# Sixteen attention heads: probabilities turned in 32x32 blocks by VectorE and moved through HBM, instead of transposed by TensorE

## The chip, the core and the metric

The kernel runs on one core of a Trainium2 chip. The core has five engines, each with its own stream of instructions, which wait for each other through semaphores: TensorE (PE in the rows), VectorE (DVE), ScalarE (ACT), GpSimd (POOL) and SyncE (SP). SyncE does no arithmetic here. It issues all the DMA transfers, through its one queue, in the order of its program. SBUF is the memory on the core, with 128 partitions; PSUM, where TensorE writes, has eight banks of 128x512 words. The metric is the device time of one execution in microseconds (us), as a median of several.

## The reference, cut to what matters

A convolution layer comes first and an attention layer second, in float32, with 512 positions. The heads of the attention layer are all that the change touches: 16 heads, each with 128 plain and 64 rotary dimensions.

```python
proj = h @ w_in
c_q, z = jnp.split(proj, [Q_LORA_RANK], axis=-1)
q = jnp.einsum('bsr,rhd->bshd', rms_norm(c_q, q_norm_g), w_uq)
q_nope, q_rope = jnp.split(q, [QK_NOPE_DIM], axis=-1)
q_rope = apply_rope(q_rope, cos[:, :, None, :], sin[:, :, None, :])
o = causal_mla_attention(q_nope, q_rope, k_nope, k_rope, v)
    # for each block of 128 queries, with the keys up to its end:
    #   s = (q_nope . k_nope + q_rope . k_rope) * scale, masked
    #   p = softmax(s);  out = p . v
o = o.reshape(bsz, seq, N_HEADS * V_HEAD_DIM) * jax.nn.silu(z)
return o @ w_out
```

## The kernel before

**Products.** Every large product is made of three: each operand is a high part, rounded, and a low part, the rest. The high part is a copy by ScalarE, the low part a subtraction by VectorE (where the source lies in PSUM) or by GpSimd (for weights).

**A pair of heads.** Heads run in pairs. The weights of a pair are one bundle, which `load_bundle` fetches and ScalarE and GpSimd split in two parts of 1024 and 1536 columns. `project_pair` makes the rotary queries and the values of both heads, `project_head` the keys and queries of one. The rotary queries then go a way of their own: ScalarE copies them to `qr_raw` (L1009), four DMAs write them with their halves swapped to `qr_swap` (L557), GpSimd rotates with three instructions (L766 to L769), ScalarE and VectorE make the high and low parts (L1015, L1445), and two DMAs put the low part in its place (L571).

**One head.** `scores` makes four blocks of queries, with 512, 384, 256 and 128 keys. `mask_scores` adds the mask, writes to `prob` and takes the maximum (L1422), `neg_top` scales the maximum (L1427), ScalarE takes the exponentials with their sums (L1067), and `normalise` divides (L1434, L1438). `prob` is 128 queries by 1280 columns. `turn` transposes it with ten 128x128 transposes on TensorE into PSUM (L1845). ScalarE makes the high part `pt_hi` from there and VectorE the low part `pt_lo` (L1468). `attend`, the values product, runs one head behind, and `gate_head` multiplies its result by the gate.

**Order.** It is written by hand: each engine has a function `head(g, s)`, run by `heads_loop`. On TensorE an odd head is its scores, keys and queries of the next pair's first head, the values product of the head before, and the turn. An even head is its scores, the values product, keys and queries of the pair's second head, rotary queries and values of the next pair, and the turn. The output projection follows in 16 chunks of its weights; its first two (`final_chunk(0)` and `(1)`) stand ahead of the last values product.

## Time and profile before

| what | us |
|---|---|
| time, median of 3 runs | 856.87 (856.75 to 857.54) |
| time of the profiled execution | 856.09 |
| its span | 853.8 |
| TensorE busy | 837.0 (98%) |
| VectorE busy | 622.3 (73%) |
| GpSimd busy | 481.5 (56%) |
| ScalarE busy | 388.8 (46%) |

The DMA queue's transfers took 30.9% of what the 16 DMA engines could do in the span. The heads begin at 555.6 us and the first chunk of the output projection at 753.5. A row of a timeline gives the start in us from the beginning of the span, the duration in us, the engine, the line, the operation with its output and inputs, and how many like it follow. Brackets at its end give an idle time before it and what ended it. A row of a table by stage gives the stretch and its length, then the busy us of PE, of the weight loads, of DVE, ACT and POOL, each with its number of instructions.

### The profile page before, as it was taken

How to read it: one execution, taken by the hardware profiler on the slowest of the kernel's cores; microseconds unless marked ns; L12 is line 12 of the kernel's file. 1: busy time of each engine (PE TensorE's matmuls, PEld its weight loads, DVE VectorE, ACT ScalarE, POOL GpSimd, SP SyncE). 2: the span in 40 equal slices, each digit the busy share in tenths (PEclk: the TensorE clock that was granted, in tenths of full speed). 3: DMA queues.
4: the chain of work that ended last, by engine and by line, in shares of the span. 5: the costliest groups of instructions: out<-in, count | busy, mean ns of one | idle time of the engine just before them, and what ended most of it. 6: DMA issues, size and time to landing. Idle time of an engine off the chain costs nothing.

```text
span 853.8 us, 11814 instructions
## 1 busy us (share of the span) xinstructions
PE 837.0 (98%) x4062; PEld 696.3 (82%) x4062; DVE 622.3 (73%) x1097; ACT 388.8 (46%) x672; POOL 481.5 (56%) x271
## 2 busy tenths in 40 slices
PE   8999999998999999999999999999999999999996
PEld 7888888887888778888888788888888888887885
DVE  2799999999999969975522660187897778786217
ACT  4555444446653378521332442364565555564210
POOL 5768888888999564772454456234342342144530
PEclk9999999999999999999999999999999999999999
DMA  6333333220233224641333335123213230214312
GB/s 219 98 93 99 98 98 99 86 86 2 73 101 98 87 75 148 197 123 50 99 101 110 98 99 146 27 75 87 79 24 83 78 81 18 68 50 173 123 49 99
DMA packets 111495, 78.99 MB, mean 93 GB/s; under 512 B 14074, under 2 KB 98144, under 8 KB 111452
## 3 DMA queue, kind: packets, MB, share of 16 engines
q1 hardware_dynamic: 111452, 78.44, 30.9%
q8 instruction: 24, 0.39, 0.2%
q14 instruction: 19, 0.16, 0.1%
HBM read 71.87 MB, written 2.10 MB: 87 GB/s over the span
## 4 chain that ended last, share of the span: by engine, by line
PE 60%; DVE 32%; DMA 3%; issue 2%; POOL 1%; ACT 1%; SPq 0%; DVEq 0%; ACTq 0%; POOLq 0%
PE bank L1538 56%; DVE bank L1182 28%; PE bank L1845 2%; DMA w_raw<-in_a_w_in_dram 1%; PE bank L1834 1%; PE bank L1835 1%; DVE bank L1174 1%; POOL w_lo L623 1%; DMA w_raw<-in_b_w_out_dram 1%; ACT w_hi L795 1%; DMA w_raw<-in_kv_w_down_dram 0%; PE bank L1717 0%; DVE bank L1166 0%; DVE fg_lo L1490 0%; DMA qr_stack<-qr_lo 0%
## 5 line engine op out<-in xcount | busy, mean ns | idle before, releaser
L623 POOL TENSOR_TENSOR w_lo<-w_raw,w_hi 128x1024 fp32r<-128x1024 f32 x102 | 252.3, 2483 | 143.1 <-ACT w_hi L795 126.3
L1182 DVE SCALAR_TENSOR_TENSOR bank<-u,conv_w,bank 128x512 f32<-128x512 f32 x364 | 243.4, 753 | 0.5
L795 ACT ACTIVATE w_hi<-w_raw 128x1024 fp32r<-128x1024 f32 x102 | 106.3, 1054 | 107.9 <-PE bank L1538 59.0
L1538 PE MATMUL bank<-xt_hi,w_lo 128*128 128x512 f32 (+1 forms) x392 | 154.0, 393 | 0.0
L1538 PE MATMUL bank<-xt_hi,w_hi 128*128 128x512 f32 (+1 forms) x392 | 153.0, 390 | 0.0
L1538 PE MATMUL bank<-xt_lo,w_hi 128*128 128x512 f32 (+1 forms) x392 | 153.0, 390 | 0.0
L1538 PEld LDWEIGHTS bank<-xt_lo,w_hi 128*128 128x128 f32 x392 | 73.7, 188 | 17.3 <-issue 0.5
L1538 PEld LDWEIGHTS bank<-xt_hi,w_lo 128*128 128x128 f32 x392 | 73.7, 188 | 17.2 <-issue 0.5
L1538 PEld LDWEIGHTS bank<-xt_hi,w_hi 128*128 128x128 f32 x392 | 73.7, 188 | 16.9
L660 POOL TENSOR_TENSOR acc<-acc,tap_product 128x512 f32<-128x512 f32 x60 | 77.9, 1298 | 8.1 <-ACT tap_product L828 2.9
L748 POOL TENSOR_TENSOR bundle_lo<-bundle_raw,bundle_hi 128x1024 fp32r<-128x1024 f32 (+1 forms) x16 | 47.0, 2957 | 60.4 <-ACT bundle_hi L1002 60.4
L1538 PE MATMUL bank<-ht_hi,w_lo 128*128 128x512 f32 (+1 forms) x208 | 76.4, 367 | 0.0
L1538 PE MATMUL bank<-ht_hi,w_hi 128*128 128x512 f32 (+1 forms) x208 | 75.8, 365 | 0.0
L1538 PE MATMUL bank<-ht_lo,w_hi 128*128 128x512 f32 (+1 forms) x208 | 75.8, 365 | 0.0
L1067 ACT ACTIVATE prob<-prob,neg_top 128x512 f32<-128x512 f32 (+1 forms) x64 | 35.4, 555 | 43.1 <-DVE neg_top L1427 43.1
L828 ACT ACTIVATE tap_product<-u,conv_w 128x512 f32<-128x512 f32 x60 | 41.6, 717 | 25.8 <-POOL acc L660 25.8
L766 POOL TENSOR_TENSOR qr_raw<-qr_raw,cos 128x512 f32<-128x512 f32 x8 | 10.4, 1297 | 73.2 <-DMA qr_swap<-qr_raw 73.2
L1538 PE MATMUL bank<-w_hi,fg_lo 128*128 128x512 f32 x128 | 51.1, 399 | 0.2 <-DVE fg_lo L1490 0.2
L1538 PE MATMUL bank<-w_hi,g_lo 128*128 128x512 f32 x128 | 51.1, 399 | 0.1
L1538 PE MATMUL bank<-w_hi,fg_hi 128*128 128x512 f32 x128 | 50.6, 395 | 0.0
L1538 PE MATMUL bank<-w_hi,g_hi 128*128 128x512 f32 x128 | 50.6, 395 | 0.0
L1538 PE MATMUL bank<-w_lo,fg_hi 128*128 128x512 f32 x128 | 50.3, 393 | 0.0
(207 smaller groups left out, 1780.1 us busy)
## 6 DMA issues: line engine op xcount, KB each, us to landing
w_raw<-in_a_w_in_dram SPq DMA_DIRECT2D x48, 512.0 KB, 3.7
w_raw<-in_b_w_in_dram SPq DMA_DIRECT2D x20, 512.0 KB, 3.6
w_raw<-in_a_w_out_dram SPq DMA_DIRECT2D x16, 512.0 KB, 4.0
w_raw<-in_b_w_out_dram SPq DMA_DIRECT2D x16, 512.0 KB, 3.5
bundle_raw<-in_b_w_uq_dram SPq DMA_DIRECT2D x16, 256.0 KB, 3.8
x_in<-in_x_dram SPq DMA_DIRECT2D x4, 512.0 KB, 5.3
res<-in_x_dram SPq DMA_DIRECT2D x4, 512.0 KB, 4.9
bundle_raw<-in_kv_w_uk_dram SPq DMA_DIRECT2D x8, 256.0 KB, 3.0
```

What stands on the lines that cost most here:

```text
L623: nc.gpsimd.tensor_tensor(w_lo[slot][:], w_raw[raw][:], w_hi[slot][:].bitcast(F32), ALU.subtract).then_inc(w_lo_ready, 1)
L660: nc.gpsimd.tensor_tensor(acc[:, t, :], acc[:, t, :], tap_product[n % 2][:], ALU.add).then_inc(product_added, 1)
L748: nc.gpsimd.tensor_tensor(bundle_lo[slot][part][:], bundle_raw[:, lo:hi], bundle_hi[slot][part][:].bitcast(F32), ALU.subtract).then_inc(bu ...
L766: nc.gpsimd.tensor_tensor(qr_raw[:], qr_raw[:], cos[:], ALU.mult).then_inc(rope_step, 1)
L795: nc.scalar.activation(w_hi[slot][:], w_raw[raw][:], ACT.Copy).then_inc(w_hi_ready, 1)
L828: nc.scalar.activation(tap_product[n % 2][:], u[:, t, k:k + SEQ], ACT.Copy, scale=tap).then_inc(product_ready, 1)
L1067: nc.scalar.activation(block_, block_, ACT.Exp, bias=neg_top[:, b:b + 1], scale=SM_SCALE, accum_out=denom[:, b:b + 1]).then_inc(exp_done, 1)
L1174: nc.vector.tensor_scalar(inner[:], u[:, t, 0:SEQ], conv_w[:, column:column + 1], vec[:, V_CONVB + t:V_CONVB + t + 1], ALU.mult, ALU.add). ...
L1182: nc.vector.scalar_tensor_tensor(out=inner[:] if k < TAPS - 1 else acc[:, t, :], in0=u[:, t, k:k + SEQ], scalar=conv_w[:, column:column + ...
L1538: last = nc.tensor.matmul(out_ap, a, b, start=(start and n == 0 and m == 0), stop=(stop and n == len(parts) - 1 and m == 2))
L1834: nc.tensor.matmul(bank[score_bank[i]][:, 0:n], stack[:, cut], kr_lo[:, 0:n], start=False, stop=False)
L1845: last = nc.tensor.transpose(bank[to_bank][:, first + k * P:first + (k + 1) * P], prob[:, (prob_at[b] + k) * P:(prob_at[b] + k + 1) * P], ...
```

## The change

- Keys, mask, scores and `prob` are laid out in pieces of 32, so that turning each 32x32 block of `prob` in place leaves its transpose up to an exchange of whole blocks. `turn_quads` is this turn, one VectorE instruction of 1280 columns.
- The exchange of blocks is done by DMA. `keep_prob` writes `prob` (640 KB) to HBM, to one of two scratches by parity; `move_prob` reads it back with four DMAs of 160 KB each into `prob_moved`, where convolution weights had been.
- ScalarE makes `pt_hi` and GpSimd `pt_lo` from `prob_moved`. VectorE has no part in it.
- There is one `prob`. `mask_scores` waits until that of the head before is in HBM.
- `neg_top` and the division of `normalise` are TENSOR_TENSOR instead of TENSOR_SCALAR, with the constant tile `minus_scale` and a spread `inv_denom`.
- The values product stands two heads behind the scores instead of one. Rotary queries and values of the next pair are projected apart, the one in the even head and the other in the odd.
- Banks are assigned anew. All scores of a head wait once for the masks of the head before.
- The third chunk of the output projection also stands ahead of the last values product. The loads of chunks 2 and 3 stand behind `move_prob` of head 14, that of chunk 4 behind `move_prob` of head 15.

```diff
-        score_bank = (0, 3, 1, 0)
-        turn_groups = ((3, ((3, 0),), 1), (1, ((1, 0),), 3), (2, ((2, 0), (0, 3 * P)), 4))
-        prob = at("prob", reg_xt, 8 * TILE + BUNDLE, [P, 10 * P])
+        score_place = ((0, 0), (3, 0), (1, 0), (1, 2 * P))
+        prob = at("prob", reg_xt, 8 * TILE + BUNDLE, [P, QUADS * LINE])
+        prob_moved = at("prob_moved", conv_w_at, 0, [P, QUADS * LINE])
+        prob_kept = [nc.dram_tensor(f"prob_kept{i}", [P, QUADS * LINE], F32).ap() for i in range(2)]
...
-        PROJ_BANK = (7, 5, 6, 7, 5, 5, 6)
-        PROJ_BANK_FIRST = (7, 5, 6, 7, 4, 5, 6)
+        PROJ_BANK = (7, 5, 6, 2, 7, 5, 6)
+        PROJ_BANK_FIRST = (7, 5, 6, 4, 7, 5, 6)
...
+            def keep_prob(h, parity):
+                sp.wait_ge(prob_turned, h + 1)
+                wait(sp, prob_landed, 16 * QUADS * (h - 1))
+                sp.dma_start(prob_kept[parity], prob[:]).then_inc(prob_written, 16)
+            def move_prob(h, parity):
+                sp.wait_ge(prob_written, 16 * (h + 1))
+                wait(sp, pt_hi_ready, RT * h)
+                wait(sp, pt_lo_ready, RT * h)
+                kept = prob_kept[parity].rearrange("(p j) (m n) -> j m p n", p=QUADS, m=QUADS)
+                for m in range(QUADS):
+                    sp.dma_start(prob_moved[QUAD * m:QUAD * (m + 1), :].rearrange("j (p n) -> j p n", p=QUADS),
+                                 kept[:, m]).then_inc(prob_landed, 16)
+            def even_head(p, slot):
+                if p > 0:
+                    move_prob(2 * p - 1, 1)
+                if p + 1 < PAIRS:
+                    swap_rotary(p + 1)
+                keep_prob(2 * p, 0)
+            def odd_head(p, slot):
+                move_prob(2 * p, 0)
+                if p == PAIRS - 1:
+                    load_output(FIN0, 2, w_out_b)
+                    load_output(FIN0, 3, w_out_b)
+                if p + 1 < PAIRS:
+                    move_rotary_lo(p + 1, 1 - slot)
+                keep_prob(2 * p + 1, 1)
+                if p + 3 < PAIRS:
+                    load_bundle(p + 3)
+                if p == PAIRS - 2:
+                    sp.wait_ge(proj_done, 6 * (PAIRS - 1))
+                    load_output(FIN0, 0, w_out_b)
+                    load_output(FIN0, 1, w_out_b)
...
+            move_prob(N_HEADS - 1, 1)
+            for n in range(SLOTS - 1, CT):
+                if n >= SLOTS:
+                    load_output(FIN0, n, w_out_b)
                 if n == SLOTS - 1:
...
+            def transposed_lo(h):
+                for i, b in enumerate(score_order):
+                    pool.wait_ge(pt_hi_ready, RT * h + i + 1)
+                    nc.gpsimd.tensor_tensor(turned_block(pt_lo, b), moved_block(b), turned_block(pt_hi, b).bitcast(F32),
+                                            ALU.subtract).then_inc(pt_lo_ready, 1)
+            def final_split_lo(n):
+                split_lo(FIN0 + n, (FIN0 + n) % 2, (FIN0 + n) % SLOTS)
+            def even_head(p, slot):
+                if not known(p) or p + 1 < PAIRS:
+                    rotate(p + 1)
+                else:
+                    pool.wait_ge(proj_done, 6 * PAIRS)
+                    final_split_lo(0)
...
+            def odd_head(p, slot):
+                if not known(p) or p > 0:
+                    transposed_lo(2 * p - 1)
+                if not known(p) or p + 2 < PAIRS:
                     for part in range(2):
-                        split_bundle_lo(2 * i + e + 2, e, part)
-            rotate(PAIRS - 1)
-            pool.wait_ge(proj_done, 7 * PAIRS)
-            for k in range(CT):
-                c = FIN0 + k
-                split_lo(c, c % 2, c % SLOTS)
+                        split_bundle_lo(p + 2, slot, part)
+                elif p == PAIRS - 1:
+                    final_split_lo(1)
+                transposed_lo(2 * p)
...
+                act.wait_ge(prob_landed, 16 * QUADS * (h + 1))
+                wait(act, pv_done, h)
+                for b in score_order:
+                    nc.scalar.activation(turned_block(pt_hi, b), moved_block(b), ACT.Copy).then_inc(pt_hi_ready, 1)
...
+            def even_head(p, slot):
+                exps(2 * p)
+                if not known(p) or p + 1 < PAIRS:
+                    keep_rotary(p + 1)
+                for n in range(2):
+                    keep_head(p, 1, n)
+                if known(p) and p == PAIRS - 1:
+                    final_split(0)
+            def odd_head(p, slot):
+                more, splits = not known(p) or p + 1 < PAIRS, not known(p) or p + 2 < PAIRS
+                if not known(p) or p > 0:
+                    transposed_hi(2 * p - 1)
+                if more:
+                    rotary_hi(p + 1, 1 - slot)
+                else:
                     final_split(1)
-                    final_hi(2)
-                    final_hi(3)
-                if s % 2 == 1:
-                    p = 2 * g + (s + 1) // 2
-                    if not isinstance(p, int) or p < PAIRS:
-                        rotary_hi(p, ((s + 1) // 2) % 2)
-                        keep_head(p, 0)
-                    transposed_hi(h)
-                    if not isinstance(p, int) or p < PAIRS - 1:
-                        for part in range(2):
-                            split_bundle_hi(p + 1, ((s + 1) // 2 + 1) % 2, part)
+                if splits:
+                    split_bundle_hi(p + 2, slot, 0)
+                exps(2 * p + 1)
+                if more:
+                    for n in range(2):
+                        keep_head(p + 1, 0, n)
                 else:
-                    keep_head(2 * g + s // 2, 1)
-                    if isinstance(h, int) and h == N_HEADS - 2:
-                        final_split(0)
-                    p = 2 * g + s // 2 + 1
-                    if not isinstance(p, int) or p < PAIRS:
-                        keep_rotary(p)
-                        keep_values(p, (s // 2 + 1) % 2)
-                    transposed_hi(h)
-                    if isinstance(h, int) and h == N_HEADS - 2:
-                        final_hi(0)
-                        final_hi(1)
-            heads_loop(act, head)
-            for n in range(CT):
-                if n > 1:
-                    final_split(n)
+                    for k in range(4):
+                        final_hi(k)
+                if splits:
+                    split_bundle_hi(p + 2, slot, 1)
+                transposed_hi(2 * p)
+                if more:
+                    for half in range(2):
+                        keep_values(p + 1, 1 - slot, half)
...
+                wait(dve, prob_written, 16 * h)
                 for i, b in enumerate(score_order):
                     n = (b + 1) * P
-                    dve.wait_ge(scores_done, RT * h + i + 1)
+                    dve.wait_ge(scores_done, RT * h + (i + 1 if i < 2 else RT))
                     nc.vector.memset(waited[:, b:b + 1], 0.0)
-                    nc.vector.tensor_tensor_reduce(prob[:, prob_at[b] * P:prob_at[b] * P + n], bank[score_bank[i]][:, 0:n],
-                                                   mask[:, SEQ - n:SEQ], 1.0, MAX_START, ALU.add, ALU.max,
-                                                   top[:, b:b + 1]).then_inc(masked, 1)
+                    nc.vector.tensor_tensor_reduce(prob_block(b), quads_first(score_bank(i, n)),
+                                                   quads_first(mask[:])[:, :, P - n // QUADS:], 1.0, MAX_START,
+                                                   ALU.add, ALU.max, top[:, b:b + 1]).then_inc(masked, 1)
                     if i % 2 == 1:
                         dve.wait_ge(masked, RT * h + i + 1)
-                        nc.vector.tensor_scalar(neg_top[:, b:b + 2], top[:, b:b + 2], -SM_SCALE, None, ALU.mult
+                        nc.vector.tensor_tensor(neg_top[:, b:b + 2], top[:, b:b + 2], minus_scale[:, 0:2], ALU.mult
                                                 ).then_inc(neg_top_ready, 1)
             def normalise(h):
@@ -1434,9 +1544,12 @@
                     nc.vector.reciprocal(inv_denom[:, pair], denom[:, pair]).then_inc(inv_ready, 1)
                     dve.wait_ge(inv_ready, 2 * h + half + 1)
                     for b in blocks:
-                        block_ = prob[:, prob_at[b] * P:(prob_at[b] + b + 1) * P]
-                        nc.vector.tensor_scalar(block_, block_, inv_denom[:, b:b + 1], None, ALU.mult
-                                                ).then_inc(prob_ready, 1)
+                        spread = inv_denom[:, b:b + 1].unsqueeze(2).broadcast_to([P, QUADS, QUAD * (b + 1)])
+                        nc.vector.tensor_tensor(prob_block(b), prob_block(b), spread, ALU.mult).then_inc(prob_ready, 1)
+            def turn_quads(h):
+                dve.wait_ge(prob_ready, RT * (h + 1))
+                nc.vector.transpose(prob[:], prob[:]).then_inc(prob_turned, 1)
...
+            def even_head(p, slot):
+                mask_scores(2 * p)
+                normalise(2 * p)
+                turn_quads(2 * p)
+                head_lo(p, 1)
+                if not known(p) or p > 0:
+                    gate_head(2 * p - 2)
+            def odd_head(p, slot):
+                more = not known(p) or p + 1 < PAIRS
+                if more:
+                    rotary_lo(p + 1, 1 - slot)
+                mask_scores(2 * p + 1)
+                normalise(2 * p + 1)
+                if more:
+                    head_lo(p + 1, 0)
+                turn_quads(2 * p + 1)
+                if not known(p) or p > 0:
+                    gate_head(2 * p - 1)
+                if more:
+                    for half in range(2):
+                        value_lo(p + 1, 1 - slot, half)
...
+            def even_head(p, slot):
+                scores(2 * p, p, 0, slot)
+                if not known(p) or p + 1 < PAIRS:
+                    project_rotary(p + 1, 1 - slot)
+                project_head(p, 1, FIRST if known(p) and p == 0 else slot)
+                if not known(p) or p > 0:
+                    attend(2 * p - 2, 0, 1 - slot)
+            def odd_head(p, slot):
+                more = not known(p) or p + 1 < PAIRS
+                scores(2 * p + 1, p, 1, slot)
+                if more:
+                    project_head(p + 1, 0, 1 - slot)
+                if not known(p) or p > 0:
+                    attend(2 * p - 1, 1, 1 - slot)
+                if more:
+                    project_values(p + 1, 1 - slot)
...
+            final_chunk(0)
             final_chunk(1)
-            attend(N_HEADS - 1, (N_HEADS - 1) % 2, ((N_HEADS - 1) // 2) % 2)
-            final_rest(2)
+            attend(N_HEADS - 2, 0, last_slot)
+            final_chunk(2)
+            attend(N_HEADS - 1, 1, last_slot)
+            final_rest(3)
```

VectorE in the middle of a pair, before: the low parts of one head's keys and queries, a gate, and the low parts of the transposed probabilities.

```order
L1457 ISA
L1458 TENSOR_TENSOR k_lo_140<-bank,k_hi_138 128x512
L1457 REGISTER_ALU
L1458 TENSOR_TENSOR q_lo_144<-bank,q_hi_142 128x512
L1475 ISA
L1475 TENSOR_TENSOR gate<-bank,gate 128x512
L1468 TENSOR_TENSOR pt_lo<-bank,pt_hi 128x4x128
L1468 TENSOR_TENSOR pt_lo<-bank,pt_hi 128x2x128
L1468 TENSOR_TENSOR pt_lo<-bank,pt_hi 128x3x128
L1468 TENSOR_TENSOR pt_lo<-bank,pt_hi 128x128
```

The same place in the changed kernel, from the division of the odd head on.

```order
L1548 TENSOR_TENSOR prob<-prob,inv_denom 128x4x128
L1548 TENSOR_TENSOR prob<-prob,inv_denom 128x4x96
L1544 RECIPROCAL inv_denom<-denom 128x2
L1545 REGISTER_ALU
L1548 TENSOR_TENSOR prob<-prob,inv_denom 128x4x64
L1548 TENSOR_TENSOR prob<-prob,inv_denom 128x4x32
L1569 ISA
L1573 TENSOR_TENSOR k_lo_141<-bank,k_hi_139 128x4x4x32
L1569 REGISTER_ALU
L1573 TENSOR_TENSOR q_lo_145<-bank,q_hi_143 128x512
L1551 ISA
L1552 STREAM_TRANSPOSE prob<-prob 128x1280
```

The four `pt_lo` are gone from VectorE, and the block turn stands behind keys and queries of the next pair.

SyncE before: the swap, the two moves of the rotary low part, and the loads of a bundle.

```order
L557 DMA qr_swap<-qr_raw 32x512 x4
L569 ISA
L571 DMA qr_stack_0_153<-qr_lo 64x512
L571 DMA qr_stack_1_154<-qr_lo 64x512
L111 ISA
L543 ISA
L543 DMA bundle_raw<-in_kv_w_uk_dram 128x2x256
L543 DMA bundle_raw<-in_kv_w_uv_dram 128x2x256
L548 ISA
L548 DMA bundle_raw<-in_b_w_uq_dram 128x4x128
L550 ISA
L550 DMA bundle_raw<-in_b_w_uq_dram 128x4x64
```

SyncE in the changed kernel, from the write of an odd head's probabilities to the rotary moves of the next pair.

```order
L624 DMA prob_kept<-prob 128x1280
L589 DMA bundle_raw<-in_kv_w_uk_dram 128x2x256
L589 DMA bundle_raw<-in_kv_w_uv_dram 128x2x256
L594 DMA bundle_raw<-in_b_w_uq_dram 128x4x128
L596 DMA bundle_raw<-in_b_w_uq_dram 128x4x64
L594 DMA bundle_raw<-in_b_w_uq_dram 128x4x128
L596 DMA bundle_raw<-in_b_w_uq_dram 128x4x64
L633 DMA prob_moved<-prob_kept 32x4x320 x4
L603 DMA qr_swap<-qr_raw 32x512 x4
L624 DMA prob_kept<-prob 128x1280
L633 DMA prob_moved<-prob_kept 32x4x320 x4
L617 DMA qr_stack_0_154<-qr_lo 64x512
```

The swap now stands behind a whole bundle and the four reads of the odd head's probabilities.

GpSimd before: a rotation, then the split of a bundle.

```order
L766 TENSOR_TENSOR qr_raw<-qr_raw,cos 128x512
L767 TENSOR_TENSOR qr_swap<-qr_swap,sin 128x512
L768 ISA
L769 TENSOR_TENSOR qr_raw<-qr_raw,qr_swap 128x512
L747 ISA
L748 TENSOR_TENSOR bundle_lo_0_160<-bundle_raw,bundle_hi_0_156 128x1024
L747 REGISTER_ALU
L748 TENSOR_TENSOR bundle_lo_1_161<-bundle_raw,bundle_hi_1_157 128x1536
```

GpSimd in the changed kernel, from a place just behind a rotation.

```order
L859 REGISTER_ALU
L860 TENSOR_TENSOR pt_lo<-prob_moved,pt_hi 128x4x128
L859 REGISTER_ALU
L860 TENSOR_TENSOR pt_lo<-prob_moved,pt_hi 128x3x128
L859 REGISTER_ALU
L860 TENSOR_TENSOR pt_lo<-prob_moved,pt_hi 128x2x128
L859 REGISTER_ALU
L860 TENSOR_TENSOR pt_lo<-prob_moved,pt_hi 128x128
L828 ISA
L829 TENSOR_TENSOR bundle_lo_0_163<-bundle_raw,bundle_hi_0_159 128x1024
L828 REGISTER_ALU
L829 TENSOR_TENSOR bundle_lo_1_164<-bundle_raw,bundle_hi_1_160 128x1536
```

Four low parts of probabilities stand between the rotation and the split of the bundle, and four more come behind it.

## Rows read from the trace of the kernel before

**Rows 1.** Busy us by stage and engine (instructions), granted clock, DMA share, GB/s.

```profile
556.00:580.00 24.00, 23.05 (x139) 20.21 (x139) 19.75 (x61) 15.59 (x35) 9.01 (x5) 1.00 0.31 78
593.70:726.70 133.00, 133.00 (x782) 117.62 (x781) 108.77 (x291) 75.56 (x177) 48.55 (x25) 1.00 0.23 59
```

**Rows 2.** Timeline of TensorE, one pair: start us, us, engine, line, operation.

```profile
646.79 0.47 PE L1538 MATMUL bank<-k_hi,q_lo 128*128 128x512 f32 x1
...
650.18 0.44 PE L1538 MATMUL bank<-ckv_hi,bundle_lo 128*128 128x512 f32 x1
...
654.42 0.40 PE L1538 MATMUL bank<-pt_hi,v_lo 128*128 128x512 f32 x1
...
656.29 1.28 PE L1845 MATMUL bank<-ident,prob 128*128 128x128 f32 x10
657.32 0.48 PE L1538 MATMUL bank<-k_hi,q_lo 128*128 128x512 f32 x1
...
673.35 0.47 PE L1538 MATMUL bank<-k_hi,q_lo 128*128 128x512 f32 x1
```

**Rows 3.** Timelines of VectorE and ScalarE: softmax of one head.

```profile
738.85 0.69 DVE L1422 CUSTOM_DVE_ANT_0 prob<-bank,mask 128x512 f32<-128x512 f32 x1
...
742.93 0.16 DVE L1434 RECIPROCAL inv_denom<-denom 128x2 f32<-128x2 f32 x1
743.12 0.81 DVE L1438 TENSOR_SCALAR prob<-prob,inv_denom 128x512 f32<-128x512 f32 x2
...
740.26 0.72 ACT L1067 ACTIVATE prob<-prob,neg_top 128x512 f32<-128x512 f32 x1 [2.23 <-DVE neg_top L1427]
...
741.59 0.49 ACT L1067 ACTIVATE prob<-prob,neg_top 128x256 f32<-128x256 f32 x1
...
742.37 0.18 ACT L1067 ACTIVATION_READ_ACCUMULATOR prob<-prob,neg_top 128x1 f32 x1
```

**Rows 4.** Timelines of ScalarE, GpSimd and VectorE: the rotary work.

```profile
669.77 0.60 ACT L1009 ACTIVATE qr_raw<-bank 128x512 f32<-128x512 f32 x1 [2.28 <-PE bank L1538]
...
674.29 1.29 POOL L766 TENSOR_TENSOR qr_raw<-qr_raw,cos 128x512 f32<-128x512 f32 x1 [8.88 <-DMA qr_swap<-qr_raw]
...
540.09 1.28 ACT L1015 ACTIVATE qr_stack<-qr_raw 64x512 fp32r<-64x512 f32 x2 [16.54 <-POOL qr_raw L769]
...
561.75 0.60 ACT L1009 ACTIVATE qr_raw<-bank 128x512 f32<-128x512 f32 x1
...
568.65 1.30 POOL L766 TENSOR_TENSOR qr_raw<-qr_raw,cos 128x512 f32<-128x512 f32 x1 [9.31 <-DMA qr_swap<-qr_raw]
...
540.82 1.41 DVE L1445 TENSOR_TENSOR qr_lo<-qr_raw,qr_stack 64x512 fp32r<-64x512 f32 x2 [35.69 <-ACT qr_stack L1015]
```

**Rows 5.** Timeline of VectorE: low parts of keys and queries.

```profile
654.83 0.69 DVE L1458 TENSOR_TENSOR k_lo<-bank,k_hi 128x512 fp32r<-128x512 f32 x1
655.43 0.68 DVE L1458 TENSOR_TENSOR q_lo<-bank,q_hi 128x512 fp32r<-128x512 f32 x1
```

**Rows 6.** DMA issues (KB, us to landing); one stretch by stage.

```profile
out_dram<-res SPq DMA_DIRECT2D x8, 256.0 KB, 2.1
...
ln_rows_b<-in_ln_b_dram SPq DMA_DIRECT2D x1, 512.0 KB, 5.6
...
562.00:565.00 3.00, 3.00 (x28) 3.00 (x27) 1.22 (x3) 1.32 (x3) 0.00 (x0) 1.00 1.10 297
```

**Rows 7.** Timelines of GpSimd, VectorE; line 1427, ns min/median/max.

```profile
754.97 2.45 POOL L623 TENSOR_TENSOR w_lo<-w_raw,w_hi 128x1024 fp32r<-128x1024 f32 x1 [4.34 <-ACT w_hi L795]
...
755.67 2.29 DVE L1490 TENSOR_TENSOR fg_lo<-gate,fg_hi 128x512 fp32r<-128x512 f32 x1
...
L1427 DVE TENSOR_SCALAR neg_top<-top x32: 168/777/2871, 558.4 to 752.2; 128x2 f32<-128x2 f32 x32
```

**Rows 8.** Chain that ended last: start us, us, what.

```profile
767.89 0.34 SPq L592
...
779.33 67.44 PE bank L1538 x288
```

286 lines of the change are left out of this document (121 added, 165 removed).

## The prediction

> **What bounds the kernel now.** The first view is the busy time of each engine in the stretch in which the sixteen heads run steadily: TensorE is busy in all of its 133.0 us at a granted clock of 1.00, VectorE in 108.8, ScalarE in 75.6, GpSimd in 48.6 [rows 1]. So the heads last as long as TensorE's own instructions. The second is TensorE's timeline of one pair of heads [rows 2]. A pair begins with its odd scores at 646.79 and the next does at 673.35, so it lasts 26.56 us. Scores take 3.39 (to 650.18), the keys and queries of one head 4.24 (to 654.42), a values product 1.87 (to 656.29), and the ten transposes of a head's probabilities 1.03 (to 657.32). Two turns are the only TensorE work that the change takes away, so a pair without them would last 26.56 - 2.06 = 24.5 us. That is the mark against which everything added must be held: a chain of the other engines and the DMA queue that needs more than 24.5 us for one pair becomes the bound.
>
> **The sum's base.** The profiled run took 856.1 us, 2.3 more than its span of 853.8; the median is 856.9, so the two can be used alike. Sixteen turns of 1.03 are 16.5 us. The 24.00 - 23.05 = 1.0 us in which TensorE is idle at the start of the heads [rows 1] go too. If TensorE never waited afterwards, the run would take 856.1 - 16.5 - 1.0 = 838.6. What remains is to count its new waits.
>
> **The new chain, step by step.** There is one buffer of probabilities, `prob`. In the new code `mask_scores(h)` first waits until `prob` of head h-1 has been written to HBM. So each head's softmax, block turn and HBM write come one after the other, and the rotary work hangs between the even and the odd head: ScalarE copies `qr_raw` only behind the four exponentials of the even head, and VectorE makes the low parts of the rotated queries (`rotary_lo`) ahead of the odd head's mask. Followed once round a pair, from "the odd head's `prob` is in HBM" to the same point a pair later:
> (a) masks of the two large blocks and their maximum, up to the first exponential: 740.26 - 738.85 = 1.41 [rows 3].
> (b) four exponentials: 742.37 + 0.18 - 740.26 = 2.29 [rows 3].
> (c) copy of `qr_raw`, 0.60, then the four swap DMAs until GpSimd can rotate: 674.29 - 670.37 = 3.92 on an empty queue [rows 4]. Together 4.5.
> (d) GpSimd's three rotation instructions of 512 columns, each like the first, 1.29 [rows 4]: 3.9.
> (e) ScalarE's two high parts and VectorE's two low parts: 540.82 + 1.41 - 540.09 = 2.14 [rows 4].
> (f) the odd head's masks (1.41), the first two exponentials (741.59 - 740.26 = 1.33 [rows 3]) and the normalisation. The change makes its TENSOR_SCALAR, of which 512 and 384 columns take 0.81 together [rows 3], a TENSOR_TENSOR. Two of these started 0.60 apart at 512 columns [rows 5], so 1280 columns (1.50), an end of 0.08 and two reciprocals, 743.12 - 742.93 = 0.19 each [rows 3], come to 2.0; the third and fourth exponential may hold them up by 0.1. Together 4.8.
> (g) the low parts of the next pair's first keys and queries, written ahead of the turn: 2 x 0.60, and 0.08 until the last has ended, 1.3 [rows 5].
> (h) the 32x32 block turn of 1280 columns. No row shows one. At the pace of a TENSOR_TENSOR it takes 0.60 x 1280/512 = 1.5. The bounds are 1.2 (the pace of TENSOR_SCALAR, 0.81 x 1280/896) and 3.0 (half the pace of a TENSOR_TENSOR). I take 1.5.
> (i) the write of 640 KB to HBM. A write of 256 KB lands after 2.1 us, and a full queue moves 297 GB/s [rows 6], so the other 384 KB add 1.3: 3.4, with a semaphore 3.5. The bounds are 2.1 and 5.6 (the slowest 512 KB load, queued behind another) [rows 6].
> The sum is 1.4 + 2.3 + 4.5 + 3.9 + 2.1 + 4.8 + 1.3 + 1.5 + 3.5 = 25.3 us. This is already 0.8 more than TensorE's 24.5.
>
> A page of the Trainium skill speaks on (h): "Vector Engine (DVE) Microarchitecture Reference", section 3.8, says that the transposing front end sustains one element per cycle and lane. An estimate from that and the 0.96 GHz of "VectorE: DVE Perf Modes", Specifications, is 1.3 us, and the chain would be 25.1.
>
> **What collides with it.** VectorE's instructions with two SBUF sources wait for a GpSimd instruction that is under way. The low part of the gated output asked at 755.67 while GpSimd ran from 754.97 to 757.42, and took 2.29 us [rows 7] where 512 columns take 0.68 [rows 5]; `neg_top`, two columns, takes anything from 0.17 to 2.87 us, 0.78 at the median [rows 7]. The change answers by making `neg_top` and the normalisation TENSOR_TENSOR, but both sources are still SBUF tiles, like those of the low part at 755.67. I take it that this doesn't help. It also puts 1280 columns of low parts per head on GpSimd, some 3.3 us at the 1.29 of 512 columns [rows 4]. GpSimd starts those of the odd head before right behind the rotation, then the bundle's first part (2.4). VectorE's two `rotary_lo` and the odd head's first `neg_top` fall into just this stretch. The first meets the rest of a 1.3 us instruction (0.6), the second one of 1.0, `neg_top` one of 2.4: 4.0 us at worst, 2.4 where `neg_top` gets in ahead of the bundle. I take 4.0, since the three low-part instructions, held up themselves, end just as `neg_top` comes. So a middle pair lasts 25.3 + 4.0 = 29.3, and TensorE waits 4.8 in it, mostly ahead of the scores.
>
> **The rest of the waits.** Five middle pairs: 5 x 4.8 = 24.0. The first pair has no values products (3.7 less work) but nearly the same chain, 27 us: 27 - 20.8 = 6.2. The seventh pair has no bundle split, 27: 2.5. The last pair has 14.8 us of TensorE work (2 x 3.4 + 4.2 + 2 x 1.9). Its softmaxes begin when head 13 is in HBM, 5.0 after the scores of head 14 have begun; to the end of the turn 6.4, the write 3.5, the softmax of head 15 again 6.4, then a gate and a low part before the output projection may begin: some 23, and 24.5 with GpSimd's share: 9.7. Then the end. Before, SyncE waited for the last values product, issued two loads of 512 KB and then the fifth chunk of the output weights; from 767.89 to the first product of that chunk at 779.33 are 11.4 us [rows 8], and chunks 2 and 3 filled them. Now chunk 2 stands ahead of the last values product, only chunk 3 (5.6) is left behind it, and 5.8 us are bare. Ahead of chunk 2 TensorE waits another 1.5 for GpSimd, which has `pt_lo` of head 14 to do first.
> All waits: 24.0 + 6.2 + 2.5 + 9.7 + 5.8 + 1.5 = 49.7. The forecast is 838.6 + 49.7 = **888.3 us**, 4% slower.
>
> At nothing I cost: the two-heads-later values product (the transposed probabilities land some 4 us after the write, a half-pair before they are used; without that cover each pair would wait for the 3.3 us of GpSimd), the strided keys of the score matmuls (the 4.8 us of waiting hide up to that; the nearest rows show no strided operand), ScalarE reading the turned blocks from SBUF instead of PSUM (0.6 for 512 columns either way, and not on the chain), and SyncE's ten more DMAs a pair (10 x 0.6 = 6 us of issue in 29).
>
> The Trainium skill, "VectorE: DVE Perf Modes", Rules for kernel authors, has TensorE do a 128x128 transpose where a PSUM destination is acceptable. It speaks against this change: 1.03 us of TensorE a head [rows 2] are exchanged for (h) and (i), 5.0 us of the new chain.
>
> **Rivals.**
> 1. The port doesn't hold up TENSOR_TENSOR forms. For it: `neg_top` was a TENSOR_SCALAR, the normalisation too. Against it: 755.67 [rows 7]. The chain is then 25.3: the middle pairs wait 0.8 each (4.0), the first 4.5, the seventh 0.8, the last 8.2, the end 7.3. That is 24.8, and 863 us: also slower.
> 2. Faster than before: no collisions, a write that lands in 2.1 and a turn of 1.2, the lower bounds. The chain is 25.3 - 1.4 - 0.3 = 23.6, below TensorE's 24.5, and only the first pair (2.8), the last (8.2 less twice 1.7, 4.8) and the end (7.3) wait: 853.5. It decides at waits of 17.5 us in all, where the turns' gain is used up.
> 3. The queue is slower than an empty one. Load of the bundle, moved probabilities and swap stand behind each other on SyncE. After a bundle the swap took 568.65 - 562.35 = 6.3 instead of 3.9 [rows 4], and a strided GpSimd operand (runs of 32) may cost half as much again. Either adds 2.4 us to seven pairs: 905.
> 4. That the change doesn't do what it says is out: no transpose of `prob` is left on TensorE.
>
> **How the numbers follow.** Forecast 0.55, rival 1 0.15, rival 3 0.20, rival 2 0.10. The write at its lower bound takes 1.4 from each of seven pairs (878), the turn at its upper bound adds 1.5 (899), and 1.6 less collision in five or six pairs gives 879. The range 860 to 908 leaves out rival 2 and the worst of rival 3. A measurement tells 0.2% (1.7 us) from no change. Faster: rival 2, 0.10. Same: 0.02, from between rivals 1 and 2. Slower: 0.88.
>
> **What would show it.** Pairs of about 29 us on TensorE, idle ahead of the scores, put down to VectorE's `k_lo`, `q_lo`; VectorE's masks waiting for the DMA of `prob`; `neg_top` still above 0.7 us on average; a keep write landing in 3.4 us; a turn of 1.5; 5 to 6 us idle ahead of the fifth output chunk. The prediction is wrong where `neg_top` is short (rival 1), where the masks don't wait for the DMA (rival 2), or where TensorE's granted clock falls in its new pauses, which no row lets me price.

## The result, and the profile after

The changed kernel takes 897.91 us (median of 4 runs, 896.53 to 898.76), against 856.81 (856.34 to 857.54): a ratio of 1.047, with a 95% interval of 1.045 to 1.049. The forecast was 888.3, with a range of 860 to 908. The profiled execution took 896.5, with a span of 894.7.

The table by stage, of the changed kernel: stretch and length, busy us of TensorE, of its weight loads, of VectorE, ScalarE and GpSimd, granted clock, DMA share, GB/s. The stretches are the first pair of heads, three middle pairs, the last stage of head 15, and the end from the fifth output chunk on.

```profile
551.60:579.09 27.49, 22.27 (x115) 19.08 (x113) 18.60 (x50) 14.23 (x29) 11.29 (x7) 0.91 0.40 115
...
608.91:639.17 30.26, 26.48 (x136) 22.92 (x137) 20.74 (x53) 14.76 (x36) 17.20 (x14) 0.94 0.55 148
639.17:669.07 29.90, 26.45 (x136) 23.00 (x137) 20.44 (x53) 14.76 (x36) 17.23 (x14) 0.94 0.55 149
669.07:698.66 29.59, 24.93 (x137) 21.47 (x137) 20.74 (x53) 14.76 (x36) 17.22 (x14) 1.00 0.55 151
...
768.71:781.72 13.01, 6.87 (x32) 6.14 (x33) 9.51 (x25) 8.96 (x23) 8.00 (x8) 0.77 0.62 200
...
817.60:894.70 77.10, 70.13 (x288) 56.14 (x288) 33.17 (x47) 12.68 (x14) 28.17 (x15) 0.94 0.28 96
```

TensorE no longer fills its time [rows 1], and no other engine does either: VectorE is busy for 20 of 30 us, GpSimd for 17. What sets the pair is a ring of waits. The granted clock has come below 1.00, which it was throughout the heads before.

VectorE, ScalarE, GpSimd and SyncE in one pair of the changed kernel, in order of time.

```profile
644.37 0.69 DVE L1532 CUSTOM_DVE_ANT_0 prob<-bank,mask 128x512 f32<-128x512 f32 x1
...
649.49 1.51 DVE L1552 STREAM_TRANSPOSE prob<-prob 128x1280 f32<-128x1280 f32 x1
...
658.28 2.52 DVE L1558 TENSOR_TENSOR qr_lo<-qr_raw,qr_stack 64x512 fp32r<-64x512 f32 x2 [5.51 <-ACT qr_stack L1121]
...
660.94 0.69 DVE L1532 CUSTOM_DVE_ANT_0 prob<-bank,mask 128x512 f32<-128x512 f32 x1
...
662.16 2.00 DVE L1537 TENSOR_TENSOR neg_top<-top,minus_scale 128x2 f32<-128x2 f32 x1
...
667.65 0.68 DVE L1573 TENSOR_TENSOR k_lo<-bank,k_hi 128x512 fp32r<-128x512 f32 x1
...
668.85 1.50 DVE L1552 STREAM_TRANSPOSE prob<-prob 128x1280 f32<-128x1280 f32 x1
...
673.49 0.06 DVE L1531 MEMSET waited<- 128x1 f32 x1 [1.37 <-DMA prob_kept<-prob]
```

```profile
645.91 0.73 ACT L1170 ACTIVATE prob<-prob,neg_top 128x512 f32<-128x512 f32 x1 [4.58 <-DVE neg_top L1537]
...
648.11 0.57 ACT L1115 ACTIVATE qr_raw<-bank 128x512 f32<-128x512 f32 x1
...
657.62 1.28 ACT L1121 ACTIVATE qr_stack<-qr_raw 64x512 fp32r<-64x512 f32 x2 [3.21 <-POOL qr_raw L850]
```

```profile
642.48 3.38 POOL L860 TENSOR_TENSOR pt_lo<-prob_moved,pt_hi 128x512 fp32r<-128x512 f32 x4
653.69 1.29 POOL L847 TENSOR_TENSOR qr_raw<-qr_raw,cos 128x512 f32<-128x512 f32 x1 [7.83 <-DMA qr_swap<-qr_raw]
...
657.54 4.25 POOL L860 TENSOR_TENSOR pt_lo<-prob_moved,pt_hi 128x512 fp32r<-128x512 f32 x4
661.76 2.38 POOL L829 TENSOR_TENSOR bundle_lo<-bundle_raw,bundle_hi 128x1024 fp32r<-128x1024 f32 x1
```

```profile
645.94 1.99 SPq L633 DMA_DIRECT2D prob_moved<-prob_kept  x4
648.71 2.45 SPq L603 DMA_DIRECT2D qr_swap<-qr_raw  x4
```

Here the predicted ring can be followed once round, from mask to mask. It lasts from 644.32, where VectorE starts the short instruction just ahead of the mask, to the same one at 673.49, 29.17 us. The other middle pairs last up to 31.1. Its terms beside the forecast:

| term | forecast | measured |
|---|---|---|
| (a) masks, up to the exponentials | 1.4 | 1.6 |
| (b) four exponentials | 2.3 | 2.2 |
| (c) copy and swap | 4.5 | 5.6 (648.11 to 653.69) |
| (d) rotation | 3.9 | 3.9 |
| (e) high and low parts, and collision | 2.1 + 1.6 | 3.2 (657.62 to 660.86) |
| (f) odd softmax, and collision | 4.8 + 2.4 | 6.8 (660.86 to 667.65) |
| (g) low parts of keys and queries | 1.3 | 1.2 |
| (h), (i) block turn and write | 1.5 + 3.5 | 4.6 (668.85 to 673.49) |

TensorE's idle times of that pair, and those at the end.

```profile
661.93 0.49 PE L1641 MATMUL bank<-pt_hi,v_lo 128*128 128x512 f32 x1 [1.98 <-POOL pt_lo L860]
669.07 0.49 PE L1641 MATMUL bank<-k_hi,q_lo 128*128 128x512 f32 x1 [0.59 <-DVE q_lo L1573]
...
781.72 0.77 PE L1641 MATMUL bank<-w_hi,fg_lo 128*128 128x512 f32 x1 [6.15 <-DVE fg_lo L1591]
798.41 0.48 PE L1641 MATMUL bank<-w_hi,fg_lo 128*128 128x512 f32 x1 [1.47 <-DVE fg_lo L1591]
...
817.60 0.77 PE L1641 MATMUL bank<-w_hi,fg_lo 128*128 128x512 f32 x1 [5.86 <-DVE fg_lo L1591]
```

The first row is new: TensorE waits for GpSimd's `pt_lo` ahead of a values product. The forecast had this at nothing, and had put the waits ahead of the scores. In the pair shown, more than half of TensorE's idle time is this one wait.

### The profile page after: what moved, and what is told of

The parts are those of the page before. It is cut to its first block, busy times and chain, and to the rows that moved or that the text cites. A ratio compares the mean times of both kernels' runs of the same rounds, so it can differ in the third digit from the quotient of the medians.

```text
span 894.7 us, 11422 instructions
## 1 busy us (share of the span) xinstructions
PE 839.2 (94%) x3902; PEld 695.3 (78%) x3902; DVE 618.5 (69%) x1050; ACT 386.7 (43%) x672; POOL 542.2 (61%) x335
## 4 chain that ended last, share of the span: by engine, by line
PE 40%; DVE 36%; DMA 6%; POOL 6%; issue 6%; ACT 3%; SPq 3%; DVEq 0%; POOLq 0%; ACTq 0%
PE bank L1641 38%; DVE bank L1288 27%; DMA qr_swap<-qr_raw 2%; POOL pt_lo L860 2%; SPq L603 1%; DVE neg_top L1537 1%; ACT prob L1170 1%; DVE prob L1548 1%; DMA prob_kept<-prob 1%; POOL qr_raw L847 1%; DVE bank L1280 1%; DVE prob L1552 1%; POOL qr_swap L848 1%; DMA x_in<-in_x_dram 1%; POOL w_lo L704 1%
## 5 line engine op out<-in xcount | busy, mean ns | idle before, releaser
L860 POOL TENSOR_TENSOR pt_lo<-prob_moved,pt_hi 128x512 fp32r<-128x512 f32 (+1 forms) x64 | 62.3, 1004 | 21.7 <-ACT pt_hi L1177 21.7
L1558 DVE TENSOR_TENSOR qr_lo<-qr_raw,qr_stack 64x512 fp32r<-64x512 f32 x16 | 17.6, 1102 | 74.5 <-ACT qr_stack L1121 74.2
L1641 PE MATMUL bank<-w_hi,fg_lo 128*128 128x512 f32 x128 | 53.3, 416 | 13.5 <-DVE fg_lo L1591 13.5
L933 ACT ACTIVATE tap_product<-u,conv_w 128x512 f32<-128x512 f32 x60 | 41.7, 717 | 25.7 <-POOL acc L741 25.7
L1641 PE MATMUL bank<-w_lo,fg_hi 128*128 128x512 f32 x128 | 52.2, 408 | 0.0
```

Source lines behind the costliest of these rows:

```text
L860: nc.gpsimd.tensor_tensor(turned_block(pt_lo, b), moved_block(b), turned_block(pt_hi, b).bitcast(F32), ALU.subtract).then_inc(pt_lo_ready, 1)
L933: nc.scalar.activation(tap_product[n % 2][:], u[:, t, k:k + SEQ], ACT.Copy, scale=tap).then_inc(product_ready, 1)
L1558: nc.vector.tensor_tensor(qr_lo[rows, :], qr_raw[rows, :], qr_stack[slot][e][rows, :].bitcast(F32), ALU.subtract).then_inc(qr_split, 1)
L1641: last = nc.tensor.matmul(out_ap, a, b, start=(start and n == 0 and m == 0), stop=(stop and n == len(parts) - 1 and m == 2))
```

## The experiments

All times are medians beside runs of the kernel before (857 us) in the same session. TensorE's first work came up to 4.5 us later in some profiled executions than in others (10.72 to 15.20 us after the span's start, by the landing of the input). So the last column gives the profiled time from the first score to the end, which is free of that, but comes from one execution; for the changed kernel it is 894.7 - 551.6 = 343.1. By the intervals, "two buffers" and "TENSOR_SCALAR" are not told apart from the changed kernel, nor "clock kept" from "turn first".

| kernel | us | ratio to before (95%) | score to end |
|---|---|---|---|
| changed | 897.9 | 1.047 (1.045 to 1.049) | 343.1 |
| turn first | 901.4 | 1.050 (1.049 to 1.052) | 346.7 |
| rotary early | 885.0 | 1.031 (1.029 to 1.034) | 330.3 |
| two buffers | 895.7 | 1.045 (1.043 to 1.047) | 340.0 |
| TENSOR_SCALAR | 897.7 | 1.046 (1.043 to 1.048) | 341.5 |
| swap first | 893.8 | 1.043 (1.041 to 1.045) | 338.6 |
| two buffers, swap first | 887.1 | 1.034 (1.032 to 1.036) | 330.9 |
| low parts on VectorE | 894.6 | 1.043 (1.041 to 1.045) | 338.6 |
| load early | 891.6 | 1.041 (1.039 to 1.044) | 332.5 |
| neg_top by ScalarE | 889.9 | 1.038 (1.035 to 1.041) | 333.3 |
| clock kept | 898.6 | 1.049 (1.047 to 1.051) | 339.1 (342.2 with the transposes ahead of the first score) |
| four edits | 862.2 | 1.006 (1.004 to 1.009) | 307.2 |
| nine edits | 888.0 | 1.034 (1.031 to 1.037) | 338.1 |

**Turn first.** VectorE, odd head:

```diff
+                turn_quads(2 * p + 1)
                 if more:
                     head_lo(p + 1, 0)
-                turn_quads(2 * p + 1)
```

> The changed kernel with one thing moved: in the odd head VectorE does the block turn ahead of the low parts of the next pair's first keys and queries (1.20 us in the changed kernel's trace), so the write to HBM starts 1.2 us earlier and the next scores 1.5 us later. Theory A (the ring through the one buffer prob, VectorE, ScalarE, GpSimd and the DMA queue sets the pair, 29.9 us): the pairs shorten by 1.2 us each, since the next mask waits for the write and not for its scores; six or seven pairs, 7 to 8 us, about 890. Rival B (TensorE is held by GpSimd's pt_lo ahead of the values product, 2.0 to 3.4 us a pair, and by the low parts ahead of the scores): the low parts come later, so the time stays at 898 or rises by up to 10.

Measured 3.5 more, where theory A had 7 less. Rival B's range holds it, though TensorE's waits for `pt_lo` became shorter here (at most 1.2 us in the middle pairs) and those ahead of the even scores longer (3.6 to 4.9 us). The low parts come later, and what of that is the clock's is asked under "Clock kept".

**Rotary early.** ScalarE and SyncE, even head:

```diff
-                exps(2 * p)
                 if not known(p) or p + 1 < PAIRS:
                     keep_rotary(p + 1)
+                exps(2 * p)
...
-                if p > 0:
-                    move_prob(2 * p - 1, 1)
                 if p + 1 < PAIRS:
                     swap_rotary(p + 1)
+                if p > 0:
+                    move_prob(2 * p - 1, 1)
```

> The changed kernel with ScalarE's copy of qr_raw ahead of the even head's exponentials instead of behind them, and SyncE's swap ahead of the four reads of the odd head's probabilities. Theory A (ring): the swap starts up to 2.2 us earlier in a pair (the four exponentials), so the seven pairs lose some 2 us each: about 884. Rival B (TensorE held by GpSimd's pt_lo): the reads of the probabilities come 2.5 us later, pt_lo with them; nothing gained, 898 or more. Rival C (the swap is slow for what else is in the queue, not for when it starts): less than 1 us a pair, above 892.

12.9 less, where theory A had 14 and the rivals 6 or less. TensorE and ScalarE of this kernel, one pair:

```profile
635.12 0.49 PE L1641 MATMUL bank<-k_hi,q_lo 128*128 128x512 f32 x1 [1.18 <-DVE q_lo L1573]
648.44 0.49 PE L1641 MATMUL bank<-k_hi,q_lo 128*128 128x512 f32 x1 [1.05 <-DVE q_lo L1573]
662.88 0.49 PE L1641 MATMUL bank<-k_hi,q_lo 128*128 128x512 f32 x1 [2.05 <-DVE q_lo L1573]
```

```profile
641.48 0.60 ACT L1115 ACTIVATE qr_raw<-bank 128x512 f32<-128x512 f32 x1 [4.20 <-PE bank L1641]
```

A pair now lasts 27.8 (635.12 to 662.88), and the copy waits for TensorE: scores, rotary queries, swap, rotation, odd softmax, low parts, scores again are a ring too, without `prob`'s write in it.

**Two buffers, swap first, and both.** `prob` gets a second buffer, the odd heads' one in four lines 2048 words apart (`prob_moved` and some other tiles move for it), and `mask_scores(h)` waits for the write of head h-2. "Swap first" is SyncE's half of the diff above.

```diff
-                wait(dve, prob_written, 16 * h)
+                wait(dve, prob_written, 16 * (h - 1))
```

> The changed kernel with two buffers of probabilities, by parity, so that a mask waits only for the write of two heads before. The odd one lies in four lines 2048 words apart, so its instructions have strided operands. Theory A (ring): the write to HBM (3.9 us with its issue) leaves the ring of a pair, but VectorE's turn, gate and low parts of the values still stand ahead of the next even mask, so it can start only some 2 us earlier: pairs of 27.9, and with the last pair about 882. Rival B (the write is covered by other waits): no change, 898. Rival D (the strided line costs VectorE more than the write did): above 898.

> The changed kernel with one thing moved: SyncE issues the four DMAs of the swap ahead of the four reads of the odd head's probabilities. In the changed kernel the swap was issued 0.6 us after ScalarE's copy of the even head, right behind the reads. New theory G (two rings of nearly the same length: the first through the one buffer prob, the second through GpSimd: odd exponentials, bundle_hi, bundle_lo, pt_lo of the even head, then SyncE's reads, which wait for that pt_lo, and behind them the swap): this cuts the second ring alone, and the first still holds the pair, so at most 0.7 us a pair is gained: 893 to 898. Theory A (only the ring through prob): the same here. Rival H (only the ring through GpSimd and SyncE): 2 us a pair, about 884.

> Two buffers of probabilities and the swap ahead of the reads, both together. With two buffers alone the time was 895.7, 2 below the changed kernel. Theory G: each of the two edits alone gains next to nothing, both together some 2 us in each of the pairs, since mask, exponentials and copy of the even head start at 642.0 instead of 644.3 in the trace with two buffers: about 882. Theory A: no more than two buffers alone, 895. Rival H: what the swap ahead gives alone.

Two buffers alone gave 2.2, not 16, and by the intervals perhaps nothing: theory A missed, and rival B was near. Theory G was then formed from its trace:

```profile
642.34 3.39 POOL L861 TENSOR_TENSOR pt_lo<-prob_moved,pt_hi 128x512 fp32r<-128x512 f32 x4
645.89 0.58 ACT L1116 ACTIVATE qr_raw<-bank 128x512 f32<-128x512 f32 x1
645.82 2.26 SPq L634 DMA_DIRECT2D prob_moved<-prob_kept  x4
648.12 2.45 SPq L604 DMA_DIRECT2D qr_swap<-qr_raw  x4
```

ScalarE's copy comes at 645.89, 2.2 us earlier than in the changed kernel. But GpSimd's `pt_lo` of the even head ended only at 645.73, SyncE's four reads followed, and the swap behind them came at 648.12, nearly as late as before. Swap first gave 4.1, inside G's bound, and both gave 10.8 where the two alone add up to 6.3 (from the first score: 12.2 against 3.1 + 4.5). The five middle pairs together, 150.6 us in the changed kernel, last 151.3, 146.4 and 140.7. More than the sum is what two rings side by side do. G's size was too high, 882 expected and 887 measured.

Swap first is no pure test of the second ring, as it shortens the first one too:

```profile
647.54 0.57 ACT L1115 ACTIVATE qr_raw<-bank 128x512 f32<-128x512 f32 x1
652.11 1.29 POOL L847 TENSOR_TENSOR qr_raw<-qr_raw,cos 128x512 f32<-128x512 f32 x1 [6.82 <-DMA qr_swap<-qr_raw]
```

From the copy to the rotation are 4.6 us here, in four of the five middle pairs, where the changed kernel needs 5.6 to 7.0. That alone could be the whole gain of this edit. What shows the second ring is the run with two buffers, in which the middle pairs gained nothing, beside the run with both.

**TENSOR_SCALAR.** `neg_top` and the division as in the kernel before:

```diff
-                        nc.vector.tensor_tensor(neg_top[:, b:b + 2], top[:, b:b + 2], minus_scale[:, 0:2], ALU.mult
+                        nc.vector.tensor_scalar(neg_top[:, b:b + 2], top[:, b:b + 2], -SM_SCALE, None, ALU.mult
```

> The changed kernel with neg_top and the normalisation as TENSOR_SCALAR again. My step (the form does not help against GpSimd): the neg_top that meets the bundle's low part takes 2.0 us in a pair as before, and the normalisation of the large blocks takes 0.8 instead of 1.16, some 0.5 a head in the ring: 1 us a pair, 890. Rival F (TENSOR_TENSOR is held up less by GpSimd than TENSOR_SCALAR): neg_top and the four TENSOR_SCALAR take at least 1 us a pair more, 905 or above.

No change in time: neither the 890 that was expected nor rival F's 905. VectorE's and GpSimd's rows of this kernel:

```profile
666.86 2.00 DVE L1537 TENSOR_SCALAR neg_top<-top 128x2 f32<-128x2 f32 x1
...
670.54 0.82 DVE L1547 TENSOR_SCALAR prob<-prob,inv_denom 128x512 f32<-128x512 f32 x2
```

```profile
666.46 2.38 POOL L829 TENSOR_TENSOR bundle_lo<-bundle_raw,bundle_hi 128x1024 fp32r<-128x1024 f32 x1
```

Either form takes 2.00 us and ends when GpSimd's instruction ends (668.86 and 668.84; in the changed kernel 664.16 and 664.14). The large blocks' division is 0.34 shorter a head, but 1.6 us from the first score on is all that came of it. TensorE's waits for `pt_lo` were 3.3 to 4.4 us in four of the five middle pairs, so the ring through GpSimd may have held the pairs; this run does not show it.

**Low parts on VectorE.** The odd head's `pt_lo`:

```diff
 VectorE, odd head
+                    transposed_lo_odd(2 * p - 1)
                 if more:
                     rotary_lo(p + 1, 1 - slot)
 GpSimd, odd head
-                    transposed_lo(2 * p - 1)
```

> The changed kernel with the four low parts of the odd head's probabilities on VectorE, ahead of the low parts of the rotated queries, where it is idle for 5.5 us, instead of on GpSimd behind the rotation (4.25 us there). Collision theory: the two qr_lo meet nothing any more (2.52 us in a pair become 1.4) and neg_top meets less of the bundle's first part (2.0 us become 1.3 or less): both rings lose 1.5 to 2 us, 884 to 888. Rival (VectorE's own four instructions now wait for the rotation on GpSimd, and push everything behind them): 898 or more. Rival B' (TensorE's wait of 2.0 to 3.4 us for pt_lo ahead of the values product is part of the bound): that wait goes too, 880 or below.

3.3 less, a third of the least that was expected. The two `qr_lo` took 1.40, as the theory said, and `neg_top` 1.44 where it had 1.3 or less. But the pauses of TensorE ahead of the even scores grew, and its clock fell:

```profile
640.86 0.79 PE L1648 MATMUL bank<-k_hi,q_lo 128*128 128x512 f32 x1 [2.61 <-DVE q_lo L1578]
```

```profile
640.86:650.00 9.14, 9.14 (x34) 8.07 (x34) 6.98 (x22) 4.45 (x14) 6.62 (x5) 0.66 0.70 219
```

Scores and rotary queries took 9.1 us at a granted clock of 0.66 (1.2 GHz for most of the stretch), and the copy `qr_raw` behind them had to wait for them. The chain that ended last goes through TensorE there. In the changed kernel the same products take 6.2 at 1.00:

```profile
639.17:645.36 6.19, 6.19 (x33) 5.46 (x34) 4.10 (x9) 2.15 (x6) 6.19 (x4) 1.00 0.52 179
```

No run keeps the clock up with this edit, so how much of the missing gain is the clock's stays open.

**Clock kept.** The kernel with the turn first, and on TensorE:

```diff
+                if e == 0:
+                    for _ in range(30):
+                        nc.tensor.transpose(bank[0][:, 0:P], ident[:], ident[:])
                 pe.wait_ge(proj_lo_ready, 6 * p + 2 + 4 * e)
```

> The kernel with the block turn ahead of the low parts (901.4), and TensorE's pauses ahead of the even scores filled with 30 transposes into a bank that the scores then overwrite. They compute nothing that is used. In that kernel such a pause was 3.6 us and TensorE then needed 7.8 us from the first score to the last product of the rotary queries, at a granted clock of 0.78, where the changed kernel needed 6.2 at 1.00; ScalarE's copy qr_raw waited 1.0 us for them. Theory K (this half clock is why that kernel did not gain): with the pauses filled the clock stays at 1.00, the products take 6.2, and the pair loses some 1 us: 893 to 896. Rival L (the clock does not matter, GpSimd's ring holds the pair): 901. Rival M (30 transposes take longer than the pause): above 901.

898.6, 2.8 less than with the turn first by the medians, though work was added. By the ratios to the runs beside each it is 1.4, and the intervals overlap; from the last work ahead of the heads to the end it is 342.2 against 346.7. Table by stage, first the kernel with the turn first, then this one, from the first even score until the rotary queries are done:

```profile
644.09:652.00 7.91, 7.91 (x34) 7.08 (x35) 5.91 (x24) 3.05 (x11) 5.08 (x5) 0.78 0.78 230
```

```profile
643.32:651.00 7.68, 7.68 (x39) 6.66 (x40) 6.45 (x23) 3.54 (x11) 5.21 (x5) 1.00 0.77 235
```

The copy came 7.9 us after the first score in the one (651.97) and 6.4 in the other (649.70). So the low clock does delay the copy, but it is at most a small part of the miss of "turn first". The middle pairs last 30.3 us on the mean with the turn first, 30.1 with the clock kept, and 30.1 in the changed kernel, where theory A had 1.2 less. The 30 transposes ahead of head 0 fill no pause and take 3.2 us (553.06 to 556.25), so the clock may be worth somewhat more outside the middle pairs. Some 7 us of what was expected stay missing in this kernel too. The ring through GpSimd, which that edit does not shorten, would explain them, but that was not tried with the turn first.

**neg_top by ScalarE.**

```diff
-                        nc.vector.tensor_tensor(neg_top[:, b:b + 2], top[:, b:b + 2], minus_scale[:, 0:2], ALU.mult
+                        nc.scalar.activation(neg_top[:, b - 1:b + 1], top[:, b - 1:b + 1], ACT.Copy, scale=-SM_SCALE
```

> The changed kernel with neg_top (two columns) made by ScalarE, right ahead of the exponentials, instead of by VectorE. In the changed kernel's middle pairs the one of the odd head took 2.0 us while GpSimd split the bundle, and 0.16 where GpSimd was idle. Theory (collision of VectorE and GpSimd, an item of 2.0 us a pair in every ring through the odd softmax): 1.5 us a pair less, since ScalarE needs some 0.3 itself; with the first and the last pair 9 to 12 us, about 887. Rival I (the wait only moves to VectorE's next instruction with two SBUF sources, the normalisation): no gain, 897. Rival J (neg_top is long because of a hand-over between instructions and not because of GpSimd): ScalarE's takes as long, no gain.

8.0 less (9.8 from the first score), with ScalarE's instruction at 0.20:

```profile
661.51 0.20 ACT L1170 ACTIVATE neg_top<-top 128x2 f32<-128x2 f32 x1 [2.16 <-DVE top L1535]
```

The wait did not move to the division: that took 1.16, as before, which is against rival I, and ScalarE's 0.20 is against rival J. The 8.0 are what it gives to take `neg_top` out of its collisions with GpSimd, 2.0 us in the odd head of a middle pair and 0.3 to 0.6 in the even one.

**Load early.** SyncE, behind the last reads:

```diff
+            load_output(FIN0, SLOTS, w_out_b)
             for n in range(SLOTS - 1, CT):
-                if n >= SLOTS:
+                if n > SLOTS:
                     load_output(FIN0, n, w_out_b)
```

> The changed kernel with one load moved: SyncE loads the fifth chunk of the output weights right behind the reads of the last head's probabilities, ahead of its wait for the last values product and the two loads for the layer norm. In the changed kernel TensorE was idle 5.86 us ahead of this chunk, and from its first product to the end took 77.1 us at a granted clock of 0.94, against 74.5 at full clock before. Theory: the wait goes, and with it the time at half clock behind it: 5.9 + 2.6 = 8.5 us less, 889.4. Rival (the chunk then waits for its split on ScalarE and GpSimd, which stand behind the last head's pt): half of the wait stays, 894.

6.3 less. In the profiled executions the end, from the first output chunk on, takes 888.9 - 784.7 = 104.2 instead of 894.7 - 781.7 = 113.0, which is 8.8 less, and TensorE no longer waits ahead of the fifth chunk. The chunk's first product, and the stretch from it to the end:

```profile
814.09 0.40 PE L1642 MATMUL bank<-w_hi,fg_lo 128*128 128x512 f32 x1
...
814.09:888.90 74.81, 67.61 (x289) 53.82 (x287) 34.59 (x46) 14.68 (x17) 28.95 (x15) 0.99 0.30 103
```

5.9 of the 8.8 are the wait, and 2.3 the lower clock behind it (77.1 at 0.94 became 74.8 at 0.99), where 5.9 + 2.6 were expected.

**Four edits.** Rotary early, load early, `neg_top` by ScalarE, and the first four gated outputs split ahead of head 15's softmax:

```diff
 ScalarE, odd head of the last pair
+                if not more:
+                    act.wait_ge(proj_done, 6 * PAIRS)
+                    for k in range(4):
+                        final_hi(k)
                 exps(2 * p + 1)
```

> The changed kernel with four edits: ScalarE's rotary copy and SyncE's swap early (alone 885.0), the fifth chunk's load early (alone 891.6), neg_top by ScalarE, and the high and low parts of the first four gated outputs ahead of the last head's softmax instead of behind it (TensorE was idle 6.15 us ahead of the first chunk of the output projection). Theory: they lie in different places and add up: 12.8 + 8.7 + about 9 + about 5 = 35, so 863, with pairs of 26; still slower than the kernel before (856.8), since TensorE alone needs 24.5 and the ring does not fall below it. Rival: rings that run in parallel take half of it, 875.

862.2, as expected, with pairs of 26.0 (619.11 to 645.09). That the gains add up fits edits which lie in different places, as the theory says; the fourth was not run alone, so its 5 us are an estimate. It is still 0.6% slower than the kernel before.

**Nine edits.** Five more moves on top, of which the first two are:

```diff
 VectorE, even head
+                head_lo(p, 1)
                 turn_quads(2 * p)
-                head_lo(p, 1)
 ScalarE, odd head
+                if more:
+                    rotary_hi(p + 1, 1 - slot)
                 if not known(p) or p > 0:
                     transposed_hi(2 * p - 1)
```

> The kernel with four edits (862.2), and five more moves in the written order, none of which adds or takes away work: in the even head VectorE makes the low parts of the keys and queries ahead of the block turn (TensorE waited 1.2 us a pair for them there); in the odd head ScalarE makes the rotated high parts ahead of pt_hi, and TensorE the values ahead of the values product; in the first pair the exponentials stand ahead of the rotary copy (TensorE idle 4.3 us there); at the end the mask of head 15 stands ahead of the first low parts, and the low parts of the fifth and sixth gated output ahead of the gate of head 14 (1.5 us idle). Theory (rings of prob, GpSimd with SyncE, and TensorE's scores through the rotation back to them, now 26.1 us a pair): the last ring falls to about 25, since qr_lo no longer meets pt_lo on GpSimd: 0.8 to 1 us in six pairs, 2.4 in the first, 2 at the end, so 853, 0.4% below the kernel before. Rival N (the values product then waits for pt_lo, which starts 1.3 us later, and that is given back): 860.

888.0, 26 more. Both sides were wrong. VectorE and GpSimd of this kernel, odd head:

```profile
632.31 3.20 DVE L1552 TENSOR_TENSOR prob<-prob,inv_denom 128x512 f32<-128x512 f32 x2
635.43 0.15 DVE L1548 RECIPROCAL inv_denom<-denom 128x2 f32<-128x2 f32 x1
635.62 4.97 DVE L1552 TENSOR_TENSOR prob<-prob,inv_denom 128x256 f32<-128x256 f32 x2
```

```profile
632.08 2.41 POOL L830 TENSOR_TENSOR bundle_lo<-bundle_raw,bundle_hi 128x1024 fp32r<-128x1024 f32 x1
635.61 3.43 POOL L830 TENSOR_TENSOR bundle_lo<-bundle_raw,bundle_hi 128x1536 fp32r<-128x1536 f32 x1 [1.12 <-ACT bundle_hi L1109]
```

`pt_lo` was made later, so the two parts of the bundle's split came later on GpSimd, and now lie over the division. The same division in the changed kernel:

```profile
665.84 1.16 DVE L1548 TENSOR_TENSOR prob<-prob,inv_denom 128x512 f32<-128x512 f32 x2
...
667.11 0.63 DVE L1548 TENSOR_TENSOR prob<-prob,inv_denom 128x256 f32<-128x256 f32 x2
```

3.20 + 4.97 us instead of 1.16 + 0.63 are 6.4 more, and the same in each of the five middle pairs, which last 32.4 us on the mean where they last 26.0 with four edits. The expectation had no such wait in it; none is written in the program, as no semaphore stands for it. TensorE's granted clock was 0.85 to 0.93 in these pairs. No run takes the five moves apart, so that the new order on ScalarE is what put the split over the division is read from the trace alone.

## Why the prediction was right, and where not

**Right in what bounds the kernel.** The turns leave TensorE, and a ring through one `prob`, the swap and the rotation takes its place. Forecast 29.3 for a middle pair, measured 29.17 in the pair shown and 30.1 on the mean of five (579.09 to 729.73). The block turn took 1.50, the value taken between 1.2 and 3.0, and the write 3.1 to 3.8, for 3.5. By the rate that the Trainium skill gives ("Vector Engine (DVE) Microarchitecture Reference", section 3.8) the turn was an estimate of 1.3; the trace shows 0.2 more, and the measurement decides. Rival 2 needed rings below 24.5, and is out. Rival 1, that the form of `neg_top` and of the division helps, is out by the 2.00 us in both forms. That the pair shown came within 0.2 of the forecast is in part luck, as the next paragraphs say.

**Where the 9.6 us between 888.3 and 897.9 are.** The profiled execution, at 896.5, is 8.2 above the forecast. By the sum's own pieces, in it: the first pair 27.5 for 27; the five middle pairs 150.6 for 146.5, 4.1 more; the seventh 26.3 for 27; the last 25.7 for 24.5; the end 113.0, 3.5 more than the 109.5 of the forecast (100.3 before, a values product of 1.9, and the two waits of 5.8 and 1.5). This makes 8.6.

- Term (c), the swap, was mis-sized: 4.5 forecast, 5.6 measured in the pair shown and 5.6 to 7.0 in the five. SyncE issues the reads and the swap back to back. With the swap ahead of the reads it took 4.6 in four of five pairs, with the bundle's loads still ahead of it, so it is the reads that cost this, and not the bundle. This is the smaller half of rival 3.
- The collisions were 1.1 (`qr_lo`, 2.52 for 1.40) and 1.9 (`neg_top`, 2.00 for 0.16), 3.0 for the 4.0 that were taken. So the sum of the shown pair came out well through two errors of opposite sign. The 2.4 that the prediction gives for the case without `neg_top`'s collision should be 1.6 by its own terms (0.6 + 1.0); the range is wide enough for either.
- "At nothing I cost: the two-heads-later values product" failed. TensorE waited 2.0 to 3.4 us for `pt_lo` in four of the five middle pairs. The ring behind it, GpSimd's split and `pt_lo`, SyncE's reads that wait for it, and the swap behind them, was not in the prediction at all. It is nearly as long as the ring that was: in the changed kernel the issue of the last read ended at 647.9, and the swap followed at 648.71, right behind ScalarE's copy. The runs with two buffers and with both edits show it.
- The last step, the end, had its waits right: 1.5 and 5.8 forecast, 1.47 and 5.86 measured. What was missing is the clock: from the fifth chunk to the end 77.1 us at 0.94, and 74.5 at 0.98 before. The prediction had named the clock as something it could not price. The run with the load early shows that it goes with the pause. The row of the kernel before:

```profile
779.33:853.80 74.47, 67.42 (x288) 53.96 (x288) 33.21 (x47) 12.69 (x14) 28.28 (x15) 0.98 0.29 99
```

The Trainium skill ("SBUF — State Buffer", Who interferes with whom) says that a VectorE instruction with two SBUF inputs contends with a GpSimd one that reads SBUF, and that the order of issue decides who is held up. The trace agrees on both sides: `neg_top` ends with GpSimd's instruction, and GpSimd's own `pt_lo` took 4.25 us beside VectorE's `qr_lo` and 3.38 elsewhere.

## What to carry to other kernels

When work leaves the busiest engine for a chain over three engines and a DMA queue, add up the chain once round a period, and then look for a second one that runs beside it: an edit on one of two equal rings can give almost nothing, and both edits more than the sum. Write beside every reordering which VectorE instructions with SBUF sources it lays over which GpSimd instructions; no wait in the program shows it, and here it cost 6.4 us of a pair. A tiny instruction that another engine can do without such a collision (two columns on ScalarE, 0.20 us) is cheap to move: here it gave 8.0 us.

## What the runs showed of the hardware that was not expected

- In the two stretches shown above, pauses of TensorE of 2.6 and 3.7 us ahead of the even scores were followed by a granted clock of 0.66 and 0.78. The same products took 9.1 and 7.9 us instead of 6.2. Not every such pause was followed by one: with the turn first, the stretch behind the pause of 3.63 us that ended at 674.28 ran at 1.00.

```profile
674.29:682.00 7.71, 7.71 (x40) 6.67 (x41) 7.01 (x24) 3.57 (x12) 5.11 (x5) 1.00 0.76 231
```

- Thirty transposes in the pause kept the clock at 1.00 in the stretch shown, and the kernel with more work was no slower.
- Two VectorE instructions of 128 and 256 columns, 0.63 us together when alone, took 4.97 beside one GpSimd instruction of 1536 columns and the `pt_lo` behind it, in each of five pairs.
